# Layer 1's 32 gate columns as an fp32 product in four column groups, and another tile in the output stage's tail

### What does this kernel compute?

```python
# layer 1 (mLSTM); w_in has 1024 rows and 2*1024 + 3*2048 + 32 columns
proj = h @ w_in
q, k, v, o, z, gp = jnp.split(
    proj, [QK_C, 2 * QK_C, 2 * QK_C + W_C, 2 * QK_C + 2 * W_C, 2 * QK_C + 3 * W_C], axis=-1)
...
gp = gp.astype(f32).reshape(bsz, L, 2, 2, H_C) + b_if.astype(f32)      # 32 gate columns
...
y = jax.nn.sigmoid(o) * hsum.astype(h.dtype) * jax.nn.silu(z)
return y @ w_out, ...
```

### What was edited?

The 32 gate columns get a buffer of their own, loaded early in the output stage, and are multiplied unsplit in fp32: four matmuls for each of the 8 row blocks and each of H2's two parts, one for each 288 tokens, that write to four groups of 32 output partitions. The sequence number 32 keeps its place in the semaphores without a split. In the tail, o (number 33) and the first z tile (34) are now projected by groups of 384 tokens, with the gates between; the plain z projection leaves `o_z_gates`. The slots' two loads change order, and so do the splits.

```diff
-    def w_split_hi(act, pair, slot):
+    def w_split_hi(act, pair, slot, after=None):
         act.wait_ge(w_loaded[slot], (pair + 1) * 16)
-        if not isinstance(pair, int) or pair >= 1:
+        if after is not None:
+            act.wait_ge(w_used, after)
+        elif not isinstance(pair, int) or pair >= 1:
             act.wait_ge(w_used, pair * 2 + slot - 1)
...
+    def gate_columns_load(sp):
+        src = a["w_in_o"][0].rearrange("(k p) n -> p k n", p=P)[:, :, a["w_in_o"].shape[2] - GATES:]
+        sp.dma_start(GCOLS[:].rearrange("p (k n) -> p k n", k=KC), src).then_inc(w_loaded[GATE_SEQ % 2], 16)
+    def gate_columns_hi(act):
+        act.wait_ge(w_loaded[GATE_SEQ % 2], (GATE_SEQ // 2 + 1) * 16)
+        act.sem_inc(w_hi, 1)
+    def gate_columns_lo(dve):
+        dve.wait_ge(w_hi, GATE_SEQ + 1)
+        dve.sem_inc(w_lo, 1)
+    def gate_columns_product(pe):
+        pe.wait_ge(w_lo, GATE_SEQ + 1)
+        for k in range(KC):
+            for m, h in enumerate((H2HI, H2LO)):
+                for g in range(4):
+                    ins = pe.matmul(PX[g * GATES:(g + 1) * GATES, 0, 0:GCHUNK], GCOLS[:, k * GATES:(k + 1) * GATES],
+                                    h[:, k, g * GCHUNK:(g + 1) * GCHUNK].bitcast(F32), start=k == 0 and m == 0,
+                                    stop=k == KC - 1 and m == 1)
+        ins.then_inc(w_used, 1)
...
                     if c == 1 and n == NS - 2 and next_tiles:
                         used(sp, l, n, 1)
-                        w_load(sp, *at_seq(SEQ), next_tiles[0])
+                        w_load(sp, *at_seq(SEQ + 2), next_tiles[1])
...
+                    if next_tiles:
+                        gate_columns_load(sp)
...
                 if n == NS - 2 and next_tiles:
                     used(sp, l, n, 3)
-                    w_load(sp, *at_seq(SEQ + 1), next_tiles[1])
+                    w_load(sp, *at_seq(SEQ + 1), next_tiles[0])
             store_x(NT - 1)
             if next_tiles:
-                w_load(sp, *at_seq(SEQ + 2), next_tiles[2])
+                w_load(sp, *at_seq(SEQ + 3), next_tiles[2])
...
                 pe.wait_ge(h2_lo, 3)
                 pe.wait_ge(scaled, 2 * NT - 4)
-                q_part(0)
+                o_part(0)
                 pe.wait_ge(h2_lo, NT - 1)
-                gates_part(0)
+                z_part(0)
                 turn(NT - 1)
                 pe.wait_ge(scaled, 2 * NT)
-                q_part(1)
-                gates_part(1)
+                o_part(1)
+                z_part(1)
                 pe.wait_ge(h2_lo, NT)
-                gates_part(2).then_inc(w_used, 1)
-                q_part(2).then_inc(w_used, 1)
+                gate_columns_product(pe)
+                o_part(2).then_inc(w_used, 1)
+                z_part(2).then_inc(w_used, 1)
...
                 if next_tiles and n == NS - 1:
                     used(act, l, NS - 3, 3)
-                    w_split_hi(act, *at_seq(SEQ))
+                    w_split_hi(act, *at_seq(SEQ + 1))
                 if l == 0 and t >= 1:
                     square_x(t - 1)
...
                 if next_tiles and n == NS - 1:
-                    w_split_hi(act, *at_seq(SEQ + 1))
+                    w_split_hi(act, *at_seq(SEQ + 2), after=SEQ)
...
         def on_tensor(pe):
-            pe.wait_ge(rows_sb, 1)
-            project(pe, *at_seq(34), 1, h2hi, h2lo)
             pe.wait_ge(*since(quarter_out, 1))
             project(pe, *at_seq(35), 0, h2hi, h2lo)
...
-            w_split_hi(act, *at_seq(34))
             outputs_over(act)
-            act.activation(by_bank(GP_ROWS[96:128, :]), PS[96:128, 1, :, 0:JW], ACT.Copy).then_inc(rows_sb, 1)
+            projected(act, *at_seq(GATE_SEQ))
+            act.activation(GP_ROWS[:], PX[:, 0, 0:GCHUNK], ACT.Copy).then_inc(rows_sb, 1)
             token_sum(T3, 1)
+            w_split_hi(act, *at_seq(35))
             plain(0)
-            w_split_hi(act, *at_seq(35))
             token_sum(T2, 2)
             plain_z(0)
             w_split_hi(act, *at_seq(36))
...
             ch.link(tt(TRAW[T4], TRAW[T3][:], h(H2HI, 0, FIRST_Q), ALU.add))
-            w_split_lo(dve, *at_seq(34))
+            w_split_lo(dve, *at_seq(35))
             tt(TRAW[T4], TRAW[T4][:], h(H2LO, 0, FIRST_Q), ALU.add).then_inc(t_raw[0], 1)
             token_lo(1, T3)
-            w_split_lo(dve, *at_seq(35))
             dve.wait_ge(*since(t_raw, 2))
```

More of the change, by code:

```diff
@@ L223, in build @@
     SSA, SSB, SSX, YSTD, XSTD = (sb("rows_" + n, [P, NT], at=z) for n in ("ssa", "ssb", "ssx", "ystd", "xstd"))
+    GATES = 4 * H
+    GATE_SEQ = 4 * KC
+    GCHUNK = T // 4
+    GCOLS = sb("gate_columns", [P, KC * GATES], at=z)
+    def gate_columns_load(sp):
[16 more added lines that the diff above has]
+        ins.then_inc(w_used, 1)
     FIRST = [[(0, 0), (1, 0), (0, 1), (1, 1), (2, 0), (2, 1), (0, 2), (1, 2), (2, 2), (0, 3), (1, 3), (2, 3)],
@@ L1377, in on_tensor, with o_part, z_part @@
             if next_tiles:
-                def gates_part(g):
-                    return project_group(pe, *at_seq(SEQ), PS[:, 1, g, 0:JW], g, h2hi, h2lo)
-                def q_part(g):
+                def o_part(g):
                     return project_group(pe, *at_seq(SEQ + 1), PS[:, 0, g, 0:JW], g, h2hi, h2lo)
+                def z_part(g):
+                    return project_group(pe, *at_seq(SEQ + 2), PS[:, 1, g, 0:JW], g, h2hi, h2lo)
                 pe.wait_ge(h2_lo, 3)
                 pe.wait_ge(scaled, 2 * NT - 4)
-                q_part(0)
+                o_part(0)
                 pe.wait_ge(h2_lo, NT - 1)
-                gates_part(0)
+                z_part(0)
                 turn(NT - 1)
                 pe.wait_ge(scaled, 2 * NT)
-                q_part(1)
-                gates_part(1)
+                o_part(1)
+                z_part(1)
                 pe.wait_ge(h2_lo, NT)
-                gates_part(2).then_inc(w_used, 1)
-                q_part(2).then_inc(w_used, 1)
+                gate_columns_product(pe)
+                o_part(2).then_inc(w_used, 1)
+                z_part(2).then_inc(w_used, 1)
         def on_scalar(act):
@@ L1457, in on_scalar @@
                         y_split_hi(act, l, n + 1, c)
+                if next_tiles and n == 8:
+                    gate_columns_hi(act)
                 if next_tiles and n == NS - 1:
                     used(act, l, NS - 3, 3)
-                    w_split_hi(act, *at_seq(SEQ))
+                    w_split_hi(act, *at_seq(SEQ + 1))
                 if l == 0 and t >= 1:
@@ L1542, in on_vector @@
                         y_split_lo(dve, l, n + 1, c)
+                if next_tiles and n == 8:
+                    gate_columns_lo(dve)
                 if next_tiles and n == NS - 1:
-                    for s in range(2):
+                    for s in (1, 2):
                         w_split_lo(dve, *at_seq(SEQ + s))
@@ L1601, in o_z_gates @@
         SUM1, SUM2, SUM4 = (sb(f"weight_sum_{n}", [P, 4 * P], at=z) for n in (1, 2, 4))
-        GP_ROWS = sb("gate_products", [P, T], at=list(z))
+        GP_ROWS = sb("gate_products", [P, GCHUNK], at=list(z))
         U2 = sb("strassen_u2", [P, HALF], at=z)
@@ L1677, in on_sync @@
             raw_load(sp, 2)
-            for n in range(2):
-                w_load(sp, *at_seq(35 + n), gate_tile(1, n))
+            w_load(sp, *at_seq(36), gate_tile(1, 1))
             sp.wait_ge(rows_sb, 1)
-            sp.dma_start(gate_rows_dram, GP_ROWS[P - 4 * H:P, :]).then_inc(gate_rows_out[0], 16)
+            for g in range(4):
+                sp.dma_start(gate_rows_dram[:, g * GCHUNK:(g + 1) * GCHUNK], GP_ROWS[g * GATES:(g + 1) * GATES, :]
+                             ).then_inc(gate_rows_out[0], 16)
             store_gate(0)
@@ L1709, in on_tensor @@
                         pe.wait_ge(*since(quarter_out, u))
-                    elif p == 1 and u > 2:
-                        pe.wait_ge(*since(gate_combined, 5 * (u - 2)))
+                    elif p == 1:
+                        pe.wait_ge(*(since(gate_combined, 5 * (u - 2)) if u > 2 else (rows_sb, 1)))
                     elif p == 2 and u == 2:
@@ L1791, in on_scalar @@
                 if u == 2:
-                    act.wait_ge(*since(gate_rows_out, 16))
+                    act.wait_ge(*since(gate_rows_out, 64))
                 else:
@@ L2067, in on_sync @@
             sp.wait_ge(cleared, 1)
-            sp.wait_ge(*since(gate_rows_out, 16))
+            sp.wait_ge(*since(gate_rows_out, 64))
             for d, r in parts:
@@ L2660, in mlstm @@
         return {"sync": on_sync, "gpsimd": on_gpsimd, "tensor": on_tensor, "scalar": on_scalar, "vector": on_vector}
-    gate_col = a["w_in_o"].shape[2] - P
     gates = o_z_gates()
     phases = [setup(), lru(), fourier(),
-              outputs(0, [in_tile(w_o, gate_col), gate_tile(0, 0), gate_tile(0, 1)], gates["early_sum"]), gates, mlstm(),
+              outputs(0, [gate_tile(0, 0), gate_tile(0, 1), gate_tile(1, 0)], gates["early_sum"]), gates, mlstm(),
```

### Where does the old version spend its time?

The page is one execution under the profiler, slowest core; times in us unless marked ns, Lnnn a source line. Parts: engine busy times, 40 slices in busy tenths (PEclk is TensorE's granted clock), DMA queues, the critical chain, the costliest instruction groups (busy, mean ns, idle before and its releaser), DMA issues.

```text
span 2007.2 us, 28917 instructions
## 1 busy us (share of the span) xinstructions
PE 1971.2 (98%) x12121; PEld 1848.0 (92%) x12121; DVE 1194.3 (60%) x1850; ACT 685.0 (34%) x907; POOL 97.8 (5%) x95
## 2 busy tenths in 40 slices
PE   6999999999999999999999999999999999999998
PEld 4999999999988888999999999999999999998887
DVE  5788788535463477766556685663654655555344
ACT  6677765222334454433333220110110110224422
POOL 0031321000100000000000000000000000000000
PEclk9999999999999999999999999999999999999999
DMA  8221213533145453223221322431421321416554
GB/s 307 69 66 48 76 38 101 182 133 138 65 155 173 145 187 121 66 70 95 67 66 50 91 65 95 139 121 28 147 98 51 131 101 63 111 64 194 179 170 142
DMA packets 222456, 221.27 MB, mean 110 GB/s; under 512 B 13714, under 2 KB 187370, under 8 KB 222210
## 3 DMA queue, kind: packets, MB, share of 16 engines
q1 hardware_dynamic: 218306, 207.18, 32.3%
q0 software_dynamic: 3872, 12.35, 1.8%
q10 hardware_dynamic: 160, 0.05, 0.0%
HBM read 180.55 MB, written 38.99 MB: 109 GB/s over the span
## 4 chain that ended last, share of the span: by engine, by line
PE 82%; DVE 12%; ACT 3%; issue 1%; DMA 1%; ACTq 0%; DVEq 0%; SPq 0%; POOL 0%; POOLq 0%
PE psum_groups L128 25%; PE psum_groups L1254 19%; PE psum_groups L2273 9%; PE psum_groups L1725 8%; PE psum_extra L1725 6%; PE psum_groups L2254 3%; PE psum_extra L2245 3%; PE psum_groups L2256 3%; PE psum_groups L712 1%; PE psum_groups L1032 1%; DVE decay_matrix L2511 1%; DVE k_rows L2498 1%; PE psum_groups L146 1%; DVE decay_matrix L2482 1%; DVE decay_matrix L2483 1%
## 5 line engine op out<-in xcount | busy, mean ns | idle before, releaser
L1254 PE MATMUL psum_groups<-w_out,y_tile_hi 128*128 128x512 f32 x1008 | 317.6, 394 | 0.0
L128 PE MATMUL psum_groups<-h_hi,w_hi 128*128 128x384 f32 x1320 | 310.2, 343 | 2.0 <-ACT q_t L2373 1.2
L128 PE MATMUL psum_groups<-h_lo,w_hi 128*128 128x384 f32 x1320 | 301.5, 336 | 0.0
L128 PE MATMUL psum_groups<-h_hi,w_lo 128*128 128x384 f32 x1320 | 301.5, 336 | 0.0
L128 PEld LDWEIGHTS psum_groups<-h_hi,w_hi 128*128 128x128 f32 x1320 | 233.6, 188 | 7.3 <-issue 2.3
L128 PEld LDWEIGHTS psum_groups<-h_lo,w_hi 128*128 128x128 f32 x1320 | 236.4, 188 | 0.0
L128 PEld LDWEIGHTS psum_groups<-h_hi,w_lo 128*128 128x128 f32 x1320 | 236.1, 188 | 0.0
L1254 PEld LDWEIGHTS psum_groups<-w_out,y_tile_hi 128*128 128x128 f32 x1008 | 189.7, 188 | 42.4
L1254 PE MATMUL psum_groups<-w_out,y_tile_lo 128*128 128x512 f32 x504 | 198.2, 393 | 0.0
L2542 DVE SCALAR_TENSOR_TENSOR state<-state,head_decay,psum_extra 128x257 f32<-128x257 f32 x112 | 54.1, 483 | 223.1 <-PE psum_groups L2256 221.1
L2273 PE MATMUL psum_groups<-w_hi,h_hi 128*128 128x256 f32 x576 | 170.5, 296 | 0.0
(11 more groups left out here) (411 smaller groups left out, 3403.7 us busy)
## 6 DMA issues: line engine op xcount, KB each, us to landing
y_tile_raw<-y_scratch SPq DMA_DIRECT2D x126, 256.0 KB, 2.9
w_raw<-in_w_in_o SPq DMA_DIRECT2D x53, 512.0 KB, 5.3
w_raw<-in_w_in_e SPq DMA_DIRECT2D x32, 512.0 KB, 4.0
w_mod_rest<-in_w_mod SPq DMA_DIRECT2D x4, 4096.0 KB, 15.6
y_scratch<-mixed_y POOLq DMA_DIRECT2D x16, 576.0 KB, 3.1
decay_matrix<-gate_rows SPq DMA_DIRECT2D x8, 1152.0 KB, 11.1
q_carry<-gate_rows SPq DMA_DIRECT2D x8, 1152.0 KB, 6.4
y_scratch<-out_gate SPq DMA_DIRECT2D x8, 1152.0 KB, 4.7
```

Of the source, the lines that this page charges most:

```text
L128: ins = pe.matmul(PS[:, group, j, 0:JW], w[:, slot, k * P:(k + 1) * P], h(k0 + k)[:, j * JW:(j + 1) * JW], start=start and k == 0 and m == ...
L1254: ins = pe.matmul(bank(n), y, w[part], start=k == 0 and m == 0, stop=k == 2 * KC - 1 and m == 2)
```

### What were the times without the change?

| | before |
|---|---|
| median of three runs | 2009.3 us (2008.9 to 2009.45) |
| profiled execution: its span, first to last instruction (no other time is given for it) | 2007.2 us |
| PE (TensorE) busy | 1971.2 us, 98% of the span |
| DVE (VectorE) busy | 1194.3 us, 60% |
| ACT (ScalarE) busy | 685.0 us, 34% |
| granted TensorE clock, mean | 0.999 |
| 512 KB loads `w_raw<-in_w_in_o`, median from issue to landing | 5.3 us over the run, 4.7 us from 768 to 800 us |
| TensorE's waits from 775 to 870 us | 0.6 us for `h_lo` (DVE), 0.3 us for the scaled rows of `x` at 781.26 us (ACT) |

### What happened to the run time?

New time over old: 1.0037, so close to no change.

The changed kernel takes 2017.1 us in the median of five runs (2015.26 to 2018.22), against 2009.3 us before: the ratio is 1.0037, with a 95% interval of 1.0026 to 1.0048. It is slower by 7.8 us. The profiled execution is the longest of the five: 2018.22 us, with a span of 2016.7 us and a mean granted clock of 0.995 (before: 0.999).

The account below looks back on a forecast made before the run. TensorE was taken as the chain where the change acts: -4.7 us for the gates, +3.1 and +4.1 us for two new waits, in sum +2.5 us, 2011.8 us, expected between 2006.5 and 2014.5 us.

Parts of the forecast that it names:

- first wait: TensorE before tile 7's transposes: ScalarE splits late-landing o ahead of tile 7's square, so they start about 3.1 us later.
- gates' product: In the tail, 64 fp32 matmuls take about 7.9 us in place of a 12.7 us weight tile, saving 4.7 us.
- strongest way to a clearly slower kernel: Gates' groups overlap only in pairs, so gates take 15.8 us and the kernel 2019.7 us; any slower outcome had chance 0.22.
- second wait: TensorE before tile 36: VectorE's low part of tile 35 waits for o's slot, so TensorE waits about 4.1 us.
- -4.7 + 3.1 + 4.1: Whole kernel: the gates' saving and the two new waits add to +2.5 us, giving 2011.8 us.

### Why was the prediction wrong?

The prediction said 2011.8 us and no change beyond 0.2%: a gain of 4.7 us by the shorter product for the gates, and two new waits of 3.1 and 4.1 us. The measured loss is 7.8 us.

- **The main cause is two waits of TensorE that the new order of the work brought, and the lower clock behind each:** 9.0 us of waits and 3.75 us of slower work by the profile, against the 4.77 us that the shorter product gave. The changed kernel took 2017.12 us. With o's weight load moved ahead on the load queue alone, which shortens the first wait, it took 2013.98 us; with tile 35's low part put back behind two passes on VectorE alone, which removes the second, 2009.79 us; with both 2007.94 us. With the waits kept but filled with useless matmuls, which held the clock, it took 2013.46 us. The kernel before took 2009.4 us beside these runs.
- **The gates' product was priced right.** 7.9 us was worked out from the modulation product, 64 instructions of 256 columns in about 3.5 us; 7.90 us was measured. The Trainium skill, "TensorEngine Tiling (Array Packing)", section "Key Properties", says that tiles of the array work independently and in parallel; the trace agrees, since the 128 instructions of 288 columns began 0.062 us apart, where 288 columns at the pace of the weight tiles (384 in 0.176 us) would take 0.132 us each, one after the other. The forecast's strongest way to a clearly slower kernel, groups that overlap only in pairs and take 15.8 us, did not happen. With the 12.67 us of the tile that went (72 matmuls at 0.176 us) this is a gain of 4.77 us.
- **The first wait was found: 3.1 us forecast, 4.5 measured in the profiled run.** It is put here as the delay of tile 7's transposes; TensorE's idle time is 4.8 us for 0.3 before. ScalarE splits o's weights ahead of the square that tile 7's transposes wait for, and they were loaded last. The forecast took the load's issue at 775.23 us from the kernel before, and a middling landing; in the profiled run it was issued at 776.33, since the row store ahead of it took 6.37 us, and landed at 781.68. The transposes began at 785.79 and not at 781.26 us. Part of this varies from run to run: with only the low part of tile 35 put back, which leaves these loads as they are, the row store took 5.30 us, TensorE waited there for 3.3 us, and the transposes began 3.1 us later than in the kernel before, counted from the issue of the row store.
- **The second wait was right: 4.1 us forecast, 4.4 measured.** VectorE works in order; the low part of tile 35 (the second o tile) stood in front of two passes and had to wait until TensorE was done with that slot, so VectorE idled 8.59 us and tile 36 (the second z tile) came late. Moved back, the wait went.
- **The step that failed is the sum, "-4.7 + 3.1 + 4.1": it prices a wait at its length, and puts the clock behind it at nothing.** Behind the first wait the granted clock was 0.50, the 1.2 GHz level, and eight transposes and 54 matmuls took 13.74 us; with the wait filled they took 10.70. That is 3.0 us, of which 2.0 show in the difference, since in the kernel before the same work took 11.77 us, with a wait of 0.6 us for h's low part that is now gone. Behind the second, tile 36's 72 matmuls took 14.45 us for 12.67, 1.8 us more. The Trainium skill, "TensorE: Matmul & The Clock Gate", section "What's actually happening", says that the array's clock is either full or half, according to how busy TensorE was; the trace agrees, with 0.32 us a matmul of 384 columns at a granted 0.50 and 0.176 us at 1.00.

Up to the first Strassen product the pieces add up, by the chains of waits and the timelines: -4.77 (gates) + 4.53 (first wait) + 1.97 (slow work behind it: 13.74 for 11.77) + 4.45 (second wait) + 1.78 (slow work behind it) = 7.96 us, where the product begins 7.89 us later than before. The forecast lacked 3.75 us for the clock and 1.8 us of the waits' size, 1.4 of them in the first wait, whose size varies. The profiled run loses 1.6 us more (its span is 9.5 us longer); of that, 1.2 us goes at the start of the mLSTM stage: TensorE waited 3.0 us there for 2.1, and the 54 matmuls behind the wait took 7.92 us for 6.40, most of which a gap of 0.9 us that stood behind them before made good.

What the forecast said of the order of things held, so its repair is shown too: with o's load moved ahead and tile 35's low part put back, which leaves a first wait of 1.5 us and no second one, the change is worth 3.3 us up to the first Strassen product, by the profile. Over the whole kernel a gain is not shown: 2007.94 us, ratio 0.9992 (0.9983 to 1.0002).

### What carries over to other kernels?

When a change reorders work, go through each in-order engine and ask what its next instruction now waits for: here one weight load and one split, moved by a few places, cost more than a product of 12.67 us cut to 7.90 gave. Price a wait of the busiest engine by its length and by the clock behind it: waits of 4.8 and 4.4 us cost another 3.0 and 1.8 us. If a wait can't be avoided, filling it with useless matmuls can give back the second part: 3.7 us here, by 44 matmuls, of which the first 20 ran 1.1 us past the wait. A filling should be no longer than the shortest wait that the runs show.

### What was not expected of the hardware?

The clock's price is not fixed by the wait's length. Behind a wait of 4.4 us tile 36's product took 14.45 us in one kernel and 15.63 in another, for 12.67 at the full clock; behind a wait of 3.2 us in the mLSTM stage, 54 matmuls took 8.61 us in one run and 6.40 in another. A wait of 1.5 us cost nothing in both profiles that have one. Yet the clock can fall without a long wait: in the run with the filled waits it was 0.50 from 1192 to 1196 us, where TensorE's longest waits were 1.2 and 1.0 us with 27 small matmuls of 40 columns each around its start, and in the run with only the low part put back 0.51 from 1188.0 to 1191.5 us, at the same place in the program; in the profile of the kernel before it was 1.00 there. A load that is issued earlier need not land as much earlier: o's weights took 7.06 and 7.13 us beside another load and a store, and 4.95 and 5.35 us when issued 4 to 5 us later (counted from the row store's issue).
